# A hybrid pool and window-attention layer on 8 cores: first group of six weight units with all token columns in one tile

## The chip, the cores and the metric

The kernel runs on the 8 NeuronCores of one Trainium2 chip (trn2), two dies of four cores. The metric is the device time of the slowest core in microseconds (us). Before the change it is 347.38 us, the median of 3 runs (346.88 to 348.21).

## The reference

One inference step of a one-layer encoder over 2048 prompt frames and 32 sample frames of width 1024, in f32:

```python
n = rmsnorm(x) * norm_mix
xp, q, k, v, gp, ga = split(n @ w_in)            # 512 | 512 | 128 | 128 | 1024 | 1024
q, k = rope(q), rope(k)                          # first 16 of 64 dims of each head
pool = pool_mix(xp) * pool_scale                 # trailing means over 2/4/8/16 frames, then 128 -> 256 per group
attn = banded_attention(q, k, v, sinks)          # 8 query heads, 2 key heads, own chunk of 64 and the one before
h = x + (sigmoid(gp) * pool + sigmoid(ga) * (attn @ w_attn_up)) @ w_out
h = h + square(relu(rmsnorm(h) @ w_up)) @ w_down # 1024 -> 4096 -> 1024
y = rmsnorm(h) * norm_final
```

The last keys, values and pool inputs are outputs too.

## The kernel before, in words

Each core owns 256 prompt frames and 4 sample frames (N = 260 columns) and holds activations with features on the 128 partitions, as 8 tiles (k = 0 to 7) of 128 features. Keys, values and pool inputs also need the 64 frames before its own and the other 28 sample frames: 352 columns (XC) for k and v, 292 for xp. The 92 side columns come as an array of their own, `x_beside`.

The weights are cut into units, each a strip of 128 output features over 1024 inputs (128 x 1024 f32, 512 KB). `UNITS` (lines 65 to 72) lists them in the order in which TensorE (PE) takes them: q0 to q3, gp0, k, v, xp0 to xp3, gp1 to gp7, ga, ao, out, 32 up, 32 down. PE multiplies in fp32r, so that each f32 operand is split into a high and a low part: ScalarE (ACT) writes the high part as a rounded copy, VectorE (DVE) the low part as the difference. Each tile of 128 inputs takes three matmuls: high x high, high x low, low x high (lines 325 to 327).

A unit is loaded by SyncE's DMA queue (SP) into one of 7 `raw` buffers, split into one of 5 `wsplit` buffers, multiplied into a PSUM bank, and read from it by ACT or DVE. Each engine runs one list of instructions in order. The function `step(u)` of ACT and of DVE holds what these do when unit u is multiplied; a table of unit numbers (`SCORES_AT`, `POOLED_AT`, `SUM_AT` and others, lines 92 to 97) puts the attention, the pooling and the norm's parts into that list. Semaphores join the engines.

The norm of x is applied late: PE multiplies gained but unnormed x, and what leaves PSUM is multiplied by 1/rms (`rms_x`).

The beginning, which the change touches:

- The first group (`HEAD`) is the four q units. Their weights come by tile k (`head`, line 304), each with the tile of x (line 305). ACT splits both (lines 655, 656), DVE takes the low parts (lines 869, 870), and PE adds tile k into the four banks with 12 matmuls (`head_products`, lines 343, 346, 349).
- GpSimd (POOL) squares x and adds the squares (lines 908, 911) beside that.
- The side columns are gained, split, squared and added apart (`gain_side`, `side_high`, `side_low`, `square_side`, `add_squares_side`).
- gp0, k and v follow as ordinary units. After gp0 PE sums the squares over partitions (line 400), ACT takes the root (line 531), DVE the reciprocal (line 725).
- POOL multiplies the rotary tables by 1/rms (line 918), then turns q0 to q3 and k (lines 923, 925). DVE fetches the partner rows by a shuffle (line 732) and adds (lines 742, 745, 746). The sums land in `qbuf`, ordered by chunk, head, frame, and in `kT`.
- The first scores (`scores(0)`, line 428) stand on PE behind xp3 (unit 10) and wait for `kT`.

## Time and profile before

| what | value |
|---|---|
| time, median of 3 runs (lowest to highest) | 347.38 us (346.88 to 348.21) |
| span of the profiled execution, slowest core (6) | 343.7 us |
| spans of the 8 cores | 342.2 to 343.7 us |
| PE busy | 321.8 us (94%) |
| DVE busy | 226.4 us (66%) |
| ACT busy | 173.8 us (51%) |
| POOL busy | 56.9 us (17%) |
| DMA moved | 57.83 MB, mean 168 GB/s |

The profiled execution has no time of its own beside its span; 347.38 less 343.7 leaves 3.7 us around the span. How busy PE is over the span, in 40 slices of 8.6 us, and the granted clock:

```
PE   7979989899999999999999999999999999999920
PEclk9999999999999999999999999999999999999975
```

PE is nearly full from the seventh slice on, and DMA is far from full there. What is not full lies in the first 80 us, and in the last 15, which hold the final norm and the stores.

### The profile page before, as it was taken

To read this page: it belongs to the slowest core of one execution; us is meant where nothing else is said; L and a number is where in the kernel's file an instruction comes from. 1 tells how busy PE (TensorE), PEld (TensorE's weight loads), DVE (VectorE), ACT (ScalarE), POOL (GpSimd) and SP (SyncE) were. 2 spreads that over 40 slices of the span, in tenths; PEclk is the share of its full clock that TensorE was granted. 3 is DMA by queue.
4 is the path that set the end of the run, shared out by engine and by line. 5 is a ranking of instruction groups with operands and counts; after the bars stand their busy time and mean duration, and the time that the engine had idled before them with its cause. 6 is when DMAs were issued, how large, how long until landed. Compare 5 with 4: busy or idle time off the path is not lost.

```text
span 343.7 us, 6384 instructions; the slowest of 8 cores (342.2 to 343.7 us)
## 1 busy us (share of the span) xinstructions
PE 321.8 (94%) x2585; PEld 315.3 (92%) x2585; DVE 226.4 (66%) x345; ACT 173.8 (51%) x316; POOL 56.9 (17%) x80
## 2 busy tenths in 40 slices
PE   7979989899999999999999999999999999999920
PEld 7869989789999999999999999999999999999920
DVE  2799899777578879868666666666445544554060
ACT  4557545765445648666555555555344434443010
POOL 3752668885000000000000000000000000000020
PEclk9999999999999999999999999999999999999975
DMA  6998946322547757738655555555555555500028
GB/s 142 284 297 221 317 160 209 125 101 70 162 156 219 210 183 215 214 125 230 205 179 183 186 183 185 181 186 182 186 185 184 186 185 183 182 3 2 0 46 79
DMA packets 20941, 57.83 MB, mean 168 GB/s; under 512 B 2992, under 2 KB 6544, under 8 KB 20912
## 3 DMA queue, kind: packets, MB, share of 16 engines
q1 hardware_dynamic: 17856, 56.12, 51.7%
q10 hardware_dynamic: 3056, 1.31, 3.1%
q8 instruction: 20, 0.33, 0.4%
q14 instruction: 9, 0.07, 0.1%
HBM read 56.13 MB, written 1.39 MB: 167 GB/s over the span
## 4 chain that ended last, share of the span: by engine, by line
PE 74%; POOL 7%; DVE 5%; DMA 4%; ACT 3%; issue 3%; SPq 2%; DVEq 0%; ACTq 0%; POOLq 0%
PE prod L325 24%; PE prod L327 24%; PE prod L326 24%; DMA xT<-x 2%; DMA raw<-weights 2%; DVE wsplit L683 2%; POOL window_sums L941 1%; DVE nL L693 1%; POOL diff L943 1%; ACT wsplit L503 1%; POOL diff L946 1%; POOL poolL L948 1%; DVE hT L888 1%; DVE rms_f L881 1%; POOL partner L923 1%
## 5 line engine op out<-in xcount | busy, mean ns | idle before, releaser
L503 ACT ACTIVATE wsplit<-raw 128x1024 fp32r<-128x1024 f32 (+2 forms) x110 | 110.3, 1004 | 104.9 <-PE prod L327 88.1
L683 DVE TENSOR_TENSOR wsplit<-raw,wsplit 128x1024 fp32r<-128x1024 f32 (+2 forms) x110 | 131.3, 1194 | 38.8 <-PE prod L327 29.9
L325 PE MATMUL prod<-nH,wsplit 128*128 128x260 f32 (+2 forms) x432 | 125.4, 290 | 1.6 <-DVE wsplit L683 1.6
L326 PE MATMUL prod<-nL,wsplit 128*128 128x260 f32 (+2 forms) x432 | 123.7, 286 | 0.0
L327 PE MATMUL prod<-nH,wsplit 128*128 128x260 f32 (+2 forms) x432 | 123.5, 286 | 0.0
L325 PEld LDWEIGHTS prod<-nH,wsplit 128*128 128x128 f32 x432 | 81.7, 189 | 3.4 <-DVE wsplit L683 1.8
L327 PEld LDWEIGHTS prod<-nH,wsplit 128*128 128x128 f32 x432 | 82.1, 190 | 0.0
L326 PEld LDWEIGHTS prod<-nL,wsplit 128*128 128x128 f32 x432 | 81.7, 189 | 0.1
L325 PE MATMUL prod<-hidH,wsplit 128*128 128x260 f32 x256 | 72.4, 283 | 0.0
L327 PE MATMUL prod<-hidH,wsplit 128*128 128x260 f32 x256 | 72.3, 283 | 0.0
L326 PE MATMUL prod<-hidL,wsplit 128*128 128x260 f32 x256 | 72.1, 282 | 0.0
L325 PEld LDWEIGHTS prod<-hidH,wsplit 128*128 128x128 f32 x256 | 48.2, 188 | 0.0
L327 PEld LDWEIGHTS prod<-hidH,wsplit 128*128 128x128 f32 x256 | 48.1, 188 | 0.0
L326 PEld LDWEIGHTS prod<-hidL,wsplit 128*128 128x128 f32 x256 | 48.1, 188 | 0.0
L955 POOL TENSOR_TENSOR hT<-hT,rms_f 128x520 f32<-128x520 f32 (+1 forms) x2 | 2.5, 1256 | 249.9 <-DVE rms_f L881 249.9
L836 DVE SCALAR_TENSOR_TENSOR relu<-prod,rms_h 128x260 f32<-128x260 f32 x32 | 13.7, 428 | 18.2 <-PE prod L327 18.2
L683 DVE TENSOR_TENSOR hidL<-relu,hidH 128x260 fp32r<-128x260 f32 x32 | 13.7, 429 | 7.0 <-ACT relu L628 7.0
L325 PE MATMUL prod<-midH,wsplit 128*128 128x260 f32 x64 | 18.1, 283 | 0.0
L326 PE MATMUL prod<-midL,wsplit 128*128 128x260 f32 x64 | 18.1, 282 | 0.0
L327 PE MATMUL prod<-midH,wsplit 128*128 128x260 f32 x64 | 18.0, 282 | 0.0
L841 DVE TENSOR_TENSOR hT<-hT,prod 128x260 f32<-128x260 f32 (+1 forms) x9 | 3.5, 395 | 21.6 <-PE prod L327 21.6
L627 ACT ACTIVATE hidH<-relu 128x260 fp32r<-128x260 f32 x32 | 13.1, 408 | 2.6 <-DVE relu L836 2.3
(162 smaller groups left out, 376.8 us busy)
## 6 DMA issues: line engine op xcount, KB each, us to landing
raw<-weights SPq DMA_DIRECT2D x94, 512.0 KB, 4.4
raw<-weights SPq DMA_DIRECT2D x8, 320.0 KB, 2.8
raw<-head SPq DMA_DIRECT2D x8, 256.0 KB, 6.5
xT<-x SPq DMA_DIRECT2D x8, 130.0 KB, 6.0
y<-hT ACTq DMA_DIRECT2D x3, 130.0 KB, 4.6
y<-hT ACTq DMA_DIRECT2D x2, 195.0 KB, 7.2
x_side<-x_beside SPq DMA_DIRECT2D x1, 368.0 KB, 9.6
rope<-tables SPq DMA_DIRECT2D x1, 352.0 KB, 11.8
```

The lines of the kernel that those rows point to most:

```text
L325: nc.tensor.matmul(out, wh, high, start=first, stop=False)
L326: nc.tensor.matmul(out, wh, low, start=False, stop=False)
L327: return nc.tensor.matmul(out, wl, high, start=False, stop=last)
L503: return nc.scalar.activation(out, in_, ACT.Copy, scale=scale)
L627: nc.scalar.activation(hidH[:, m, :], relu[:, m % 2, :], ACT.Square).then_inc(s_fH.sem, 1)
L683: return tt(out, x, f(high), ALU.subtract)
L693: stt(out=nL[:, k, lo:lo + N], in0=src[:, k, :], scalar=gain[:, k:k + 1], in1=f(nH[:, k, lo:lo + N]), op0=ALU.mult, op1=ALU.subtract).then ...
L836: stt(out=relu[:, m % 2, :], in0=bank(kind, m), scalar=0.0, in1=rms_h[:, :], op0=ALU.max, op1=ALU.mult).then_inc(s_relu.sem, 1)
L841: tt(hT[:, m, cols], hT[:, m, cols], bank(kind, m)[:, cols], ALU.add).then_inc(s_down.sem, 1)
L881: nc.vector.reciprocal(r, r).then_inc(s_r.sem, 1)
L888: tt(out, out, r.unsqueeze(1).to_broadcast([P, hi - lo, HALF_N]), ALU.mult).then_inc(s_y[eng].sem, 1)
L923: tt(pair, pair, rope[:, 1, lo:hi], ALU.mult)
```

## The change

- The first group holds six units: q0 to q3, k and v. Their weights come by tile k as one contiguous block (`head[k]`, 384 KB), the first in two halves. They have buffers of their own (`head_raw`, `head_split`), so that SP loads the following units without waiting for the group.
- x comes with its side columns in one tile of 352 columns (176 KB), the first four tiles on ACT's DMA queue, the others on SP's. All that was done apart for the side columns is gone.
- q goes to the four `prod` banks, k to `turned`, v to `mixed`, and gp0, now the unit behind the group, to bank 0 of `score`, a seventh bank.
- ACT squares x and DVE adds the squares (352 columns each); POOL does neither. PE sums the squares in the middle of gp0. DVE multiplies the rotary tables by 1/rms, in place of POOL.
- `partner` has five buffers. DVE shuffles q0 to q3 ahead of the reciprocal, k behind it, and adds the turned ones at units 7, 8 and 9.
- `qbuf` has the four heads innermost, so that one instruction writes all 260 columns of a head at a step of 16 bytes. The attention's output is written into `attH` and `attL` with the heads innermost in the source.
- There are 10 matmuls of warm-up in place of 9.

```diff
-MIXER = [("q", m, 0) for m in range(NJ)] + [("gp", 0, 0), ("k", 0, 0), ("v", 0, 0)]
+MIXER = [("q", m, 0) for m in range(NJ)] + [("k", 0, 0), ("v", 0, 0), ("gp", 0, 0)]
...
-HEAD = 4
+HEAD = NJ + KV
+FIRST_PARTS = [(0, HEAD_W // 2), (HEAD_W // 2, HEAD_W)]
 RAW = 7
 SPLIT = 5
+X_AHEAD = 5
+X_BY_ACT = 4
...
-FIRST_BANKS = 3
-SIDE = XC - N
...
-SUM_AT, ROOT_AT, INVERT_AT, ROTATE_AT, VALUES_TURNED_AT = 4, 2, 2, 4, 8
+VALUES_TURNED_AT = 8
+ROTATE_AT = {7: [0, 1], 8: [2], 9: [3, 4]}
...
-WARM_UP = 9
+WARM_UP = 10
...
-        xT = own("xT", [P, KD, N])
-        x_side, side = own("x_side", [P, KD, SIDE]), own("side", [P, KD, SIDE])
-        side_sq = own("side_sq", [P, KD, SIDE])
...
+        head_split = nc.alloc_sbuf_tensor_at("head_split", [P, KD, 2, HEAD_W], F32R, offset=at_head_split)
+        xT = own("xT", [P, KD, XC])
...
-        partner, v_normed = own("partner", [P, 2, XC]), own("v_normed", [P, XC])
-        qbuf = own("qbuf", [P, NJ * N])
+        qbuf = own("qbuf", [P, N, NJ])
...
+            if p < BANKS:
+                return prod[p][:, 0:hi - lo]
             if p < FIRST_BANKS:
-                return (score[:, 0, 0:N], turned[:, 0:N], mixed[:, 0:N])[p]
-            return prod[p % BANKS][:, 0:hi - lo]
+                return (turned, mixed, score[:, 0, :])[p - BANKS][:, 0:hi - lo]
+            return prod[(p - FIRST_BANKS) % BANKS][:, 0:hi - lo]
...
-                elif u >= RAW:
-                    sp.wait_ge(*s_headL.at(KD - 1))
...
             for k in range(KD):
-                sp.dma_start(head_raw[:, k, :], head[:, k, :]).then_inc(head_in[k], 16)
-                sp.dma_start(xT[:, k, :], x[:, k, :]).then_inc(x_in[k], 16)
-            sp.dma_start(x_side[:, :, :], x_beside).then_inc(side_in, 16)
+                parts = FIRST_PARTS if k == 0 else [(0, HEAD_W)]
+                for part, (lo, hi) in enumerate(parts):
+                    done = head_first_in if part else head_in[k]
+                    sp.dma_start(head_raw[:, k, lo:hi], head[k, :, lo:hi]).then_inc(done, 16)
+                if k >= X_BY_ACT:
+                    sp.dma_start(xT[:, k, :], x[k]).then_inc(x_in[k], 16)
             for u in range(HEAD, len(UNITS)):
                 load_unit(u)
-                if u == HEAD + 1:
+                if u == HEAD + 2:
...
+                    pe.wait_ge(*s_headH.at(k, 0))
                     pe.wait_ge(*s_nH.at("x", k))
                     for u in range(HEAD):
-                        nc.tensor.matmul(bank(*PRODUCTS[u]), part(u, 0), high, start=first, stop=False)
-                    pe.wait_ge(*s_headL.at(k))
+                        if (k, u) == (0, HEAD // 2):
+                            pe.wait_ge(*s_headH.at(0, 1))
+                        nc.tensor.matmul(bank(*PRODUCTS[u]), weight(u, 0), nH[:, k, columns(u)], start=first, stop=False)
+                    pe.wait_ge(*s_headL.at(k, 0))
                     for u in range(HEAD):
-                        nc.tensor.matmul(bank(*PRODUCTS[u]), part(u, 1), high, start=False, stop=False)
+                        if (k, u) == (0, HEAD // 2):
+                            pe.wait_ge(*s_headL.at(0, 1))
+                        nc.tensor.matmul(bank(*PRODUCTS[u]), weight(u, 1), nH[:, k, columns(u)], start=False, stop=False)
                     pe.wait_ge(*s_nL.at("x", k))
                     for u in range(HEAD):
-                        ins = nc.tensor.matmul(bank(*PRODUCTS[u]), part(u, 0), low, start=False, stop=last)
+                        ins = nc.tensor.matmul(bank(*PRODUCTS[u]), weight(u, 0), nL[:, k, columns(u)], start=False, stop=last)
...
+            def tokens_of(rows, lo, hi):
+                return qbuf[rows, lo:hi, :].rearrange("p n j -> p (n j)")
...
-                    row_tiles(u, 0, KD)
-                if u == SUM_AT:
-                    pe.wait_ge(*s_acc_x.at())
-                    pe.wait_ge(*s_acc_side.at())
-                    sum_squares("x", acc[:, :]).then_inc(s_sum.sem, 1)
+                    if u == HEAD:
+                        row_tiles(u, 0, KD // 2)
+                        pe.wait_ge(*s_acc_x.at(KD - 1))
+                        sum_squares("x", acc[:, :]).then_inc(s_sum.sem, 1)
+                        row_tiles(u, KD // 2, KD)
...
+            def square_x(k):
+                if k >= X_AHEAD:
+                    act.wait_ge(*s_acc_x.at(max(k - X_AHEAD, 1)))
+                nc.scalar.activation(x_squares[:, k % X_AHEAD, :], xT[:, k, :], ACT.Square).then_inc(s_sq_x.sem, 1)
...
+                copy(attH[:, :, c * CH:c * CH + w].rearrange("p j n -> p n j"),
+                     mixed[:, 0:NJ * w].rearrange("p (n j) -> p n j", j=NJ)).then_inc(s_aH.sem, 1)
...
+            act.dma_start(xT[:, 0, :], x[0]).then_inc(x_in[0], 16)
             act.dma_start(vec[:, :], vectors).then_inc(vec_in, 16)
+            for k in range(1, X_BY_ACT):
+                act.dma_start(xT[:, k, :], x[k]).then_inc(x_in[k], 16)
             act.wait_ge(start, 1)
             nc.scalar.activation(warm[:, 0:1], eps, ACT.Sqrt)
             act.wait_ge(vec_in, 16)
             for k in range(KD):
-                act.wait_ge(head_in[k], 16)
-                act.wait_ge(x_in[k], 16)
-                copy(head_split[:, k, 0, :], head_raw[:, k, :]).then_inc(s_headH.sem, 1)
-                gained_high("x", k)
+                parts = FIRST_PARTS if k == 0 else [(0, HEAD_W)]
+                for part, (lo, hi) in enumerate(parts):
+                    act.wait_ge(head_first_in if part else head_in[k], 16)
+                    copy(head_split[:, k, 0, lo:hi], head_raw[:, k, lo:hi]).then_inc(s_headH.sem, 1)
+                    if part == 0:
+                        act.wait_ge(x_in[k], 16)
+                        gained_high("x", k)
+                square_x(k)
             split_high(HEAD)
-            side_high()
-            square_side()
-            for u in range(len(UNITS)):
+            split_high(HEAD + 1)
+            for i in range(NJ):
+                qk_copy(i)
+            root("x")
+            qk_copy(NJ)
+            for u in range(HEAD + 2, HEAD + SPLIT):
+                split_high(u)
+            for u in range(HEAD, len(UNITS)):
...
-            def gain_side():
-                dve.wait_ge(side_in, 16)
-                tt(side[:, :, :], x_side[:, :, :], g_mix.unsqueeze(2).to_broadcast([P, KD, SIDE]), ALU.mult).then_inc(s_side.sem, 1)
-            def side_low():
-                dve.wait_ge(*s_sideH.at())
-                low(nL[:, :, 0:HALO], side[:, :, 0:HALO], nH[:, :, 0:HALO])
-                low(nL[:, :, HALO + N:XC], side[:, :, HALO:SIDE], nH[:, :, HALO + N:XC]).then_inc(s_sideL.sem, 1)
-            def add_squares_side():
-                dve.wait_ge(*s_sq.at("x", "side"))
-                for n in (4, 2):
-                    link(tt(side_sq[:, 0:n, :], side_sq[:, 0:n, :], side_sq[:, n:2 * n, :], ALU.add))
-                tt(acc[:, 0:HALO], side_sq[:, 0, 0:HALO], side_sq[:, 1, 0:HALO], ALU.add)
-                tt(acc[:, HALO + N:XC], side_sq[:, 0, HALO:SIDE], side_sq[:, 1, HALO:SIDE], ALU.add).then_inc(s_acc_side.sem, 1)
+            def add_square_x(k):
+                dve.wait_ge(*s_sq_x.at(k))
+                if k >= 2:
+                    dve.wait_ge(*s_acc_x.at(k - 1))
+                before = x_squares[:, 0, :] if k == 1 else acc[:, :]
+                tt(acc[:, :], before, x_squares[:, k % X_AHEAD, :], ALU.add).then_inc(s_acc_x.sem, 1)
...
-                if i < NJ:
-                    bring_partners(i + 1)
+                q, pair = qk_raw[:, i, 0:hi - lo], partner[:, i, 0:hi - lo]
                 dve.wait_ge(*s_turn.at(i))
-                if i == NJ:
-                    ins = tt(kT[:, :], q, pair, ALU.add)
-                else:
-                    by_chunk = lambda ap: ap[:, 0:MAIN].rearrange("p (c n) -> p c n", c=CHUNKS)
-                    tt(qC[:, :, i, :], by_chunk(q), by_chunk(pair), ALU.add)
-                    ins = tt(qS[:, i, :], q[:, MAIN:N], pair[:, MAIN:N], ALU.add)
-                ins.then_inc(s_rot.sem, 1)
-                dve.wait_ge(*s_rot.at(i))
+                tt(kT[:, :] if i == NJ else qbuf[:, :, i], q, pair, ALU.add).then_inc(s_rot.sem, 1)
+            def scale_rope():
+                dve.wait_ge(rope_in, 16)
+                tt(rope[:, :, :], rope[:, :, :], rms_x[:, :].unsqueeze(1).to_broadcast([P, 2, XC]), ALU.mult).then_inc(s_rope.sem, 1)
+            def v_out():
+                dve.wait_ge(*s_unit.at(NJ + 1))
+                tt(v_normed[:, :], bank("v", 0), rms_x[:, :], ALU.mult).then_inc(s_vn.sem, 1)
...
-                if u == INVERT_AT:
-                    split_low(u + LOW_AHEAD)
-                    bring_partners(0)
-                    invert("x")
-                    dve.wait_ge(*s_r.at("x"))
...
-            gain_side()
+                if k >= 2:
+                    add_square_x(k - 1)
+            add_square_x(KD - 1)
             split_low(HEAD)
-            side_low()
-            add_squares_side()
+            split_low(HEAD + 1)
             nc.vector.tensor_scalar(nsink[:, :], sinks, -1.0, None, ALU.mult)
-            for u in range(1, len(UNITS)):
+            for i in range(NJ):
+                bring_partners(i)
+            invert("x")
+            split_low(HEAD + 2)
+            dve.wait_ge(*s_r.at("x"))
+            scale_rope()
+            v_out()
+            bring_partners(NJ)
+            split_low(HEAD + 3)
+            for u in range(HEAD, len(UNITS)):
...
-            for k in range(KD):
-                pool.wait_ge(x_in[k], 16)
-                link(tt(sq[:, k, :], xT[:, k, :], xT[:, k, :], ALU.mult))
-                if k >= 1:
-                    before = sq[:, 0, :] if k == 1 else own_acc
-                    add = tt(own_acc, before, sq[:, k, :], ALU.add)
-                    if k < KD - 1:
-                        link(add)
-            add.then_inc(s_acc_x.sem, 1)
-            pool.wait_ge(rope_in, 16)
-            pool.wait_ge(*s_r.at("x"))
-            link(tt(rope[:, :, :], rope[:, :, :], rms_x[:, :].unsqueeze(1).to_broadcast([P, 2, XC]), ALU.mult))
+            pool.wait_ge(*s_rope.at())
```

How this moves the instructions. PE at the second tile of the first group (`score`, `turned`, `mixed`, `prod` are PSUM banks, `nH` and `nL` the high and low part of gained x, `wsplit` here the first group's weights), before:

```order
L343 MATMUL score<-nH,wsplit 128x260
L343 MATMUL turned<-nH,wsplit 128x260
L343 MATMUL mixed<-nH,wsplit 128x260
L343 MATMUL prod<-nH,wsplit 128x260
L346 MATMUL score<-nH,wsplit 128x260
L346 MATMUL turned<-nH,wsplit 128x260
L346 MATMUL mixed<-nH,wsplit 128x260
L346 MATMUL prod<-nH,wsplit 128x260
L349 MATMUL score<-nL,wsplit 128x260
L349 MATMUL turned<-nL,wsplit 128x260
L349 MATMUL mixed<-nL,wsplit 128x260
L349 MATMUL prod<-nL,wsplit 128x260
```

and of the changed kernel:

```order
L365 MATMUL prod<-nH,head_split 128x260 x4
L365 MATMUL turned<-nH,head_split 128x352
L365 MATMUL mixed<-nH,head_split 128x352
L370 MATMUL prod<-nH,head_split 128x260 x4
L370 MATMUL turned<-nH,head_split 128x352
L370 MATMUL mixed<-nH,head_split 128x352
L373 MATMUL prod<-nL,head_split 128x260 x4
L373 MATMUL turned<-nL,head_split 128x352
L373 MATMUL mixed<-nL,head_split 128x352
```

A tile now has 18 matmuls, six of them of 352 columns, where it had 12 of 260.

DVE, the last tiles of the first group and what follows it to the first shuffle, before:

```order
L693 SCALAR_TENSOR_TENSOR nL<-xT,vec,nH 128x260
L699 TENSOR_TENSOR side<-x_side,vec 128x736
L683 TENSOR_TENSOR wsplit<-raw,wsplit 128x1024
L683 TENSOR_TENSOR nL<-side,nH 128x8x64
L683 TENSOR_TENSOR nL<-side,nH 128x8x28
L710 TENSOR_TENSOR side_sq<-side_sq 128x368
L710 TENSOR_TENSOR side_sq<-side_sq 128x184
L711 TENSOR_TENSOR acc<-side_sq 128x64
L712 TENSOR_TENSOR acc<-side_sq 128x28
L875 TENSOR_SCALAR nsink<-vec 128x6
L683 TENSOR_TENSOR wsplit<-raw,wsplit 128x1024 x2
L732 STREAM_SHUFFLE partner<-qk_raw 128x260
```

and of the changed kernel:

```order
L719 TENSOR_TENSOR head_split<-head_raw,head_split 128x768
L728 SCALAR_TENSOR_TENSOR nL<-xT,vec,nH 128x352
L736 TENSOR_TENSOR acc<-acc,sq 128x352 x2
L719 TENSOR_TENSOR wsplit<-raw,wsplit 128x1024 x2
L893 TENSOR_SCALAR nsink<-vec 128x6
L754 STREAM_SHUFFLE partner<-qk_raw 128x260 x4
```

Seven instructions on side columns are gone, each tile has an addition of squares, and all four q shuffles stand together.

DVE from the reciprocal on, before (`gate_p` is gp0's output, `wsplit` 128x1024 the low part of an ordinary unit):

```order
L725 RECIPROCAL rms_x<-rms_x 128x352
L683 TENSOR_TENSOR wsplit<-raw,wsplit 128x1024
L826 TENSOR_TENSOR gate_p<-prod,rms_x 128x260
L683 TENSOR_TENSOR wsplit<-raw,wsplit 128x1024
L732 STREAM_SHUFFLE partner<-qk_raw 128x260
L745 TENSOR_TENSOR qbuf<-qk_raw,partner 128x4x64
L746 TENSOR_TENSOR qbuf<-qk_raw,partner 128x4
```

and of the changed kernel:

```order
L749 RECIPROCAL rms_x<-rms_x 128x352
L719 TENSOR_TENSOR wsplit<-raw,wsplit 128x1024
L765 TENSOR_TENSOR rope<-rope,rms_x 128x704
L769 TENSOR_TENSOR v_normed<-mixed,rms_x 128x352
L754 STREAM_SHUFFLE partner<-qk_raw 128x352
L719 TENSOR_TENSOR wsplit<-raw,wsplit 128x1024
L841 TENSOR_TENSOR gate_p<-score,rms_x 128x260
L719 TENSOR_TENSOR wsplit<-raw,wsplit 128x1024
L805 TENSOR_TENSOR rms_x<-rms_x,cst 128x16
L806 TENSOR_TENSOR xb<-prod,rms_x 128x292
L719 TENSOR_TENSOR wsplit<-raw,wsplit 128x1024
L760 TENSOR_TENSOR qbuf<-qk_raw,partner 128x260 x2
```

The tables' product, v's and k's shuffle stand ahead of the gate, and the first two rotations behind the first pool input.

## Rows read from the trace of the kernel before

**Rows 1.** Spans and mean granted TensorE clock of two cores.
```profile
core 3: 343.3 us, clock 0.978
core 6: 343.7 us, clock 0.982
```

**Rows 2.** Timeline of PE, core 6: start us, duration us, engine, line, what, [idle before].
```profile
6.79 0.42 PE L343 MATMUL mixed<-nH,wsplit 128*128 128x260 f32 x1
...
11.75 0.36 PE L343 MATMUL score<-nH,wsplit 128*128 128x260 f32 x1 [0.49 <-ACT nH L503]
...
24.81 0.39 PE L325 MATMUL prod<-nH,wsplit 128*128 128x260 f32 x1 [1.59 <-DVE wsplit L683]
25.04 0.28 PE L326 MATMUL prod<-nL,wsplit 128*128 128x260 f32 x1
...
27.70 0.28 PE L327 MATMUL prod<-nH,wsplit 128*128 128x260 f32 x1
...
28.58 0.32 PE L326 MATMUL prod<-nL,wsplit 128*128 128x352 f32 x1
...
36.15 0.29 PE L325 MATMUL prod<-nH,wsplit 128*128 128x292 f32 x1
```

**Rows 3.** Timeline of DVE in the first group, core 6.
```profile
5.78 0.69 DVE L683 TENSOR_TENSOR wsplit<-raw,wsplit 128x512 fp32r<-128x512 f32 x1 [5.78 <-ACT wsplit L503]
...
6.39 0.48 DVE L693 SCALAR_TENSOR_TENSOR nL<-xT,vec,nH 128x260 fp32r<-128x260 f32 x1
...
14.68 1.10 DVE L683 TENSOR_TENSOR wsplit<-raw,wsplit 128x512 fp32r<-128x512 f32 x1
...
15.70 0.97 DVE L693 SCALAR_TENSOR_TENSOR nL<-xT,vec,nH 128x260 fp32r<-128x260 f32 x1
```

**Rows 4.** Timeline of POOL in the first group, core 6.
```profile
15.31 1.08 POOL L911 TENSOR_TENSOR acc<-acc,sq 128x260 f32<-128x260 f32 x1
```

**Rows 5.** Timeline of ACT, core 6: splits that waited for a DMA.
```profile
10.57 0.63 ACT L503 ACTIVATE wsplit<-raw 128x512 fp32r<-128x512 f32 x1 [2.68 <-DMA xT<-x]
...
19.57 0.63 ACT L503 ACTIVATE wsplit<-raw 128x512 fp32r<-128x512 f32 x1 [3.68 <-DMA xT<-x]
...
22.44 1.06 ACT L503 ACTIVATE wsplit<-raw 128x1024 fp32r<-128x1024 f32 x1 [1.83 <-DMA raw<-weights]
```

**Rows 6.** The same, core 0.
```profile
11.31 0.63 ACT L503 ACTIVATE wsplit<-raw 128x512 fp32r<-128x512 f32 x1 [2.61 <-DMA xT<-x]
```

**Rows 7.** Stretches, core 6: length, PE PEld DVE ACT POOL busy, clock, DMA share, GB/s.
```profile
5.00:10.00 5.00, 4.13 (x19) 3.86 (x19) 2.67 (x4) 2.06 (x4) 2.44 (x3) 1.00 0.87 143
20.00:25.00 5.00, 3.12 (x21) 2.49 (x20) 4.73 (x6) 3.17 (x7) 1.98 (x3) 1.00 0.91 297
```

**Rows 8.** The same columns, a stretch of core 0.
```profile
15.00:20.00 5.00, 5.00 (x34) 5.00 (x33) 5.00 (x6) 1.44 (x4) 4.53 (x7) 0.74 0.96 274
```

**Rows 9.** Timeline of PE, core 5, around its longest wait.
```profile
12.23 0.49 PE L343 MATMUL score<-nH,wsplit 128*128 128x260 f32 x1 [2.02 <-ACT nH L503]
...
15.74 0.28 PE L346 MATMUL score<-nH,wsplit 128*128 128x260 f32 x1
```

**Rows 10.** Timeline of DVE after the first group, core 6.
```profile
29.47 2.33 DVE L725 RECIPROCAL rms_x<-rms_x 128x352 f32<-128x352 f32 x1
31.83 1.23 DVE L683 TENSOR_TENSOR wsplit<-raw,wsplit 128x1024 fp32r<-128x1024 f32 x1
...
40.18 0.41 DVE L745 TENSOR_TENSOR qbuf<-qk_raw,partner 128x256 f32<-128x256 f32 x1
```

**Rows 11.** Timeline of POOL, core 6.
```profile
40.37 0.83 POOL L923 TENSOR_TENSOR partner<-partner,rope 128x260 f32<-128x260 f32 x1 [1.73 <-DVE partner L732]
```

**Rows 12.** Timeline of PE, core 6, at the first scores.
```profile
50.72 0.72 PE L428 MATMUL score<-kT,qbuf 64*128 64x128 f32 x8 [0.94 <-DVE kT L742]
```

**Rows 13.** The same, core 3: xp0's first matmul and the first scores.
```profile
35.08 0.29 PE L325 MATMUL prod<-nH,wsplit 128*128 128x292 f32 x1
...
50.47 0.72 PE L428 MATMUL score<-kT,qbuf 64*128 64x128 f32 x8 [1.67 <-DVE kT L742]
```

148 lines of the change are left out of this document (70 added, 78 removed).

## The prediction

> **What bounds the kernel now.** I read the page's busy shares first. PE is busy 94% of the span and nearly without a gap after the first quarter, with DMA half idle there, so only time that PE loses in the first 80 us can be won. The cores end within 1.5 us of each other; I follow core 6, the slowest [rows 1].
>
> The timeline of PE gives its pace. In gp0 the matmuls of 260 columns start 0.121 us apart (22 steps from 25.04 to 27.70), those of 352 columns 0.161 us apart (47 steps from 28.58 to 36.15) [rows 2]. At 6.79 one of 260 columns takes 0.42 us instead of 0.28: there the array still runs at 1.2 GHz, not 2.4 [rows 2].
>
> From 11.75, the third tile's start, to 36.15, xp0's start, are 24.4 us. The work in it is 6 tiles x 12 x 0.121 = 8.7, gp0 24 x 0.121 = 2.9, k and v 48 x 0.161 = 7.7, and the sum of squares some 0.3: 19.6. So 4.8 us are lost, 1.6 of them at gp0, which waits for its low part [rows 2]. Most of the rest is DVE. With POOL at work beside it [rows 4] the low part of a tile's weights takes 1.10 us and that of x 0.97, where the same two took 0.69 and 0.48 in the first tile [rows 3]. That is about 1.9 us a tile, started one behind the other, against 1.45 us of matmuls; five tiles lose 2.4.
>
> Ahead of this lie late tiles. The third tile's split waited until 10.57 for its DMA [rows 5], and core 6 got 143 GB/s from 5 to 10 us, against 297 from 20 to 25 [rows 7].
>
> At the other end of the change, the first scores wait 0.94 us for kT, and start 50.72 - 36.15 = 14.57 us after xp0 [rows 12, 2].
>
> **The first group: six units.** The matmuls stay the same in number and columns; k and v's are moved to where PE waits. A tile costs 12 x 0.121 + 6 x 0.161 = 2.42 us. Three engines must keep up with that.
>
> - DVE: low part of 768 columns, between 0.69 for 512 [rows 3] and 1.23 for 1024 [rows 10], say 0.96; x's low part 0.48 x 352/260 = 0.65; the new addition, by the 0.41 for 256 columns [rows 10], 0.55. Together 2.16, below 2.42, as POOL has nothing to do there now. At the contended prices (1.10 and 0.97, scaled) it would be 3.5 and DVE the bound; I exclude that, since POOL's next work waits for the scaled tables.
> - ACT: 0.85 for the weights (between 0.63 for 512 and 1.06 for 1024 [rows 5]), and two passes over 352 columns at about 0.5: 1.9.
> - DMA: a tile is 384 + 176 = 560 KB, where it was 256 + 130 = 386. The group needs 4480 KB in place of 3088. Before, 3088 KB of tiles were in at 19.57, and with x's side columns and gp0's weights 3968 KB at 22.44 [rows 5]. At 297 GB/s [rows 7] another 512 KB takes 1.8 us: the last tile is in at 24.2, gp0's weights at 26.0, xp0's at 27.8.
>
> The second tile decides the start. The first two are 1120 KB, nearly the 1158 KB of three tiles before, which were in at 10.57, with PE following at 11.75 [rows 5, 2]. Wider splits add 0.3: PE starts the second tile at 12.05. The first tile, 18 matmuls from about 6.2 on (some three steps ahead of the one at 6.79), is over by then even at the slow clock, at 6.2 + 4.84 = 11.0. Its second half of weights, x1 to x3 on the other queue and the tenth warm-up matmul have the same cover.
>
> From 12.05 the seven tiles run at PE's pace: 7 x 2.42 = 16.9, to 28.95. The last tile is needed at 12.05 + 14.5 - 1.5 = 25.1 and in at 24.2. gp0 finds its weights split at 26.0 + 1.06 + 1.23 = 28.3. Then gp0 2.9 and the sum 0.3: xp0 starts at 32.15, where it started at 36.15. **First term: -4.0.** Its bounds are those of the second tile: if it is early, PE never waits (first rival), if it is late and cold, 2.5 less is won (second rival).
>
> **From the group to the first scores.** What was on POOL and in four waits is now on DVE, in one list, and kT stands at its end. From the reciprocal on DVE has: reciprocal 2.33, six low parts of units (8 to 13) at 1.23 = 7.4 [rows 10], the tables' product (704 columns) 0.9, and twelve small ones (v, k's shuffle, gate, the mask, three pool inputs, four rotations, kT) at 0.41 to 0.55 = 5.0: 15.6. The reciprocal can start some 2.4 after the group's end (half of gp0 1.45, the sum 0.3, the root as one ACT pass 0.6), so kT is ready about 18.0 after it. POOL's rotations, ten at some 0.83 [rows 11] from 7 on, end at 15 and are not last. PE is at the scores after gp0 and the sum 3.2, four xp units of 24 x 0.121 x 292/260 = 3.25, and v's transposes, an estimated 0.6: 16.8. The wait is then 1.2 where it was 0.94, and the scores start 14.8 after xp0 by this count. Unseen waits within the list come on top; core 3, where DVE was later, had 50.47 - 35.08 = 15.39 [rows 13]. I take 15.2, a loss of 0.6, with bounds 0 (DVE finds everything ready) and 2.9 (four low parts beside POOL's rotations at 1.10/0.69 of 1.23, so 0.73 more each [rows 3]). A late DVE also delays xp1 or xp2 by their low parts, but that is the same lateness, paid once. Nothing absorbs it: from the first scores to the end core 3 took 343.3 - 50.47 = 292.8, core 6 293.0, though core 3 had waited 0.7 longer [rows 1, 12, 13]. **Second term: +0.6.**
>
> **Edits at nothing.** The seventh bank frees nothing that PE waited for. POOL reaches its pooling some 1 us earlier against xp0; core 3's rows say that this chain has slack. Attention copies with heads innermost: bounds 0 and twice their 0.4 us (below, last rival); they stand off PE's path, so nothing. Nothing changes behind unit 22.
>
> **Sum.** -4.0 + 0.6 = -3.4 on the span of 343.7: 340.3. The 3.7 us between that span and the median stay: 344.0.
>
> **Rivals.**
>
> First, the early stretch gets fast. Nothing shows why 5 to 10 us gave 143 GB/s; before, tiles were read as pieces of 2 KB and 1 KB strewn over the arrays, now each is one block like the units that came at 297. Then the second tile is there before PE has done the first, and only the clock costs: start 6.2, 8 x 2.42 = 19.4 of matmuls, and 2.4 for a first tile at the slow clock: group's end 28.0, xp0 31.2, so -4.95 + 0.6, 343.0; with the clock up at once, 340.6. I put it at 342. Against it: the tiles after 10 us had the old layout and came quickly.
>
> Second, starved and slow. On core 0 the third tile came at 11.31 [rows 6], and its granted clock fell to 0.74 from 15 to 20 us [rows 8]. Core 5's PE waited 2.02 us, ran its next matmul at 0.49 us and was fast again only at 15.74 [rows 9]: 3.5 us at 1.2 GHz, which costs 1.75. The changed kernel's first tile may be done at 8.5 and then PE waits 3.5 us, longer than core 5's. The slowest core decides. Then xp0 is 0.75 + 1.75 later: -1.5 + 0.6, 346.5. Core 6 itself went through a wait of 0.49 at full pace, which is why this is not my first case. The Trainium skill (TensorE: Matmul & The Clock Gate, Part 1) says that half rate is the default and that an idle array falls back to it; by that rule this rival holds on every core that waits long, and the trace agrees for core 5.
>
> Third, slower than before: bytes. The group cannot end before 4480 KB are in. If the 1392 KB beyond the 3088 of 19.57 came at 143 GB/s, the last tile would be in at 29.6, the group end at 33.5, xp0 start at 36.7: +0.55 + 0.6, 348.5. It decides from a last tile at 28.5, a rate of 160. For it: rows 7 show that rate once. Against it: only ahead of 10 us.
>
> Fourth, strides. Four rotations and ten attention copies now write at steps of 16 bytes and more, of which this trace has no example. Twice 0.41 for each: 1.6 on kT's chain, up to 1 more in the attention: 346.5. The Trainium skill (SBUF — State Buffer, Door 1: The DMA port swizzle) speaks for it: accesses that leave a 16-byte line each time pay a penalty. No row here shows one.
>
> **Numbers.** Forecast 0.45, first rival 0.22, second 0.20, third 0.06, fourth 0.07. A run tells 0.5% from no change: faster is below 345.6, slower above 349.1. Faster: 0.43 + 0.22 + 0.05 + 0.03 = 0.73. Slower: 0.02 of the third, 0.01 elsewhere. The forecast's own range is 342.8 to 345.2. The range starts at 341.2, inside the first rival, and ends at 346.6, which takes in most of the second and fourth.
>
> **What would show it.** DVE's tile of about 2.2 us with no long ones; PE steps of 2.42 us from the second tile to gp0 without waits; the second tile's split at 10.5 and no slow stretch behind it; group's end at 29; no wait at gp0; xp0 at 32; scores 15.2 after xp0, with a wait on kT of 1.0 to 1.6. I am wrong if DVE or DMA keeps PE waiting from tile to tile, if the clock falls in the group on the slowest core, or if xp1 or xp2 waits by more than 1 us.

## The result, and the profile after

The changed kernel takes 349.45 us, the median of 4 runs (349.12 to 349.59); beside it, the kernel before took 347.47 us (4 runs, 346.88 to 348.21). The ratio is 1.0047, with a 95% interval of 1.0028 to 1.0067: slower, by 2.0 us from median to median and by 1.6 by the ratio, where 344.0 was forecast and 346.6 was the end of the range. The profiled execution took 349.48 us by itself, with these spans [rows 1 for before]:

```profile
core 3: 340.6 us, clock 0.981
...
core 7: 347.7 us, clock 0.963
```

Inside the group of six units the engines keep the pace that was forecast. Timeline of DVE, core 7, one tile; its columns are those of rows 2:

```profile
16.47 0.96 DVE L719 TENSOR_TENSOR head_split<-head_raw,head_split 128x768 fp32r<-128x768 f32 x1
17.34 0.58 DVE L728 SCALAR_TENSOR_TENSOR nL<-xT,vec,nH 128x352 fp32r<-128x352 f32 x1
17.84 0.52 DVE L736 TENSOR_TENSOR acc<-acc,sq 128x352 f32<-128x352 f32 x1
```

The start of the group is another matter. The first tile on PE, the second tile's split on ACT, and a stretch with the columns of rows 7, all of core 7:

```profile
7.38 0.72 PE L365 MATMUL prod<-nH,head_split 128*128 128x260 f32 x4 [2.12 <-ACT nH L531]
8.03 0.84 ACT L531 ACTIVATE head_split<-head_raw 128x768 fp32r<-128x768 f32 x1
5.00:10.00 5.00, 2.88 (x16) 2.72 (x15) 2.70 (x5) 3.51 (x7) 0.00 (x0) 0.80 0.92 230
```

The second tile was there when ACT came to it at 8.03. From 5 to 10 us the core got 230 GB/s (220 to 248 on the eight cores), where 143 had been read before (core 6). What set the start of the second tile was PE itself: it began the first tile at 7.38, was at half clock from 8.0 to 11.4, and went on to the second tile at 11.38 without a wait.

Timeline of PE, core 7, in place of rows 2 and 12: second tile, end of the group, xp0, the first scores and what follows them, and a wait that was not there before:

```profile
11.38 0.66 PE L365 MATMUL prod<-nH,head_split 128*128 128x260 f32 x4
...
28.18 0.28 PE L345 MATMUL score<-nH,wsplit 128*128 128x260 f32 x1
...
31.67 0.30 PE L345 MATMUL prod<-nH,wsplit 128*128 128x292 f32 x1
...
44.99 0.30 PE L347 MATMUL prod<-nH,wsplit 128*128 128x292 f32 x1
49.46 1.24 PE L454 MATMUL score<-kT,qbuf 64*128 64x128 f32 x8 [4.17 <-DVE kT L760]
50.63 0.58 PE L345 MATMUL prod<-nH,wsplit 128*128 128x260 f32 x1
51.01 0.42 PE L346 MATMUL prod<-nL,wsplit 128*128 128x260 f32 x1
...
87.76 0.65 PE L485 MATMUL mixed<-prT,vW 128*64 128x256 f32 x4 [1.52 <-ACT prT L531]
```

A tile of DVE is 2.06 us, seven tiles of PE last 28.18 - 11.38 = 16.8 us (2.40 each), without a wait. xp0 starts at 31.67, between 30.42 and 32.05 on the eight cores; before, it started between 34.63 and 36.49, so that it comes 4.1 us earlier on the mean of the cores, and on core 6 by itself. But the first scores, 14.57 us behind xp0 before (core 6), start 17.80 behind it on every core, and the 0.94 us of waiting for kT are now 4.17. The new wait at 86 stands on four cores (1.3 to 1.5 us); on the others it is 0.2 us or nothing. The matmuls behind the first scores take 0.42 us: the array runs at 1.2 GHz. The stretches of core 7, to be read like rows 7 (the granted clock is the third number from the end):

```profile
45.00:50.00 5.00, 0.83 (x7) 0.59 (x7) 4.78 (x6) 1.06 (x1) 4.94 (x8) 0.90 0.64 162
50.00:55.00 5.00, 5.00 (x28) 4.78 (x25) 3.17 (x5) 2.00 (x11) 2.43 (x4) 0.50 0.29 99
```

Half clock lasts 6.8 us on seven cores (49.0 to 55.8 on core 7) and 3.4 on core 3. On cores 1 and 2 a second spell of 3.4 us stands behind the wait at 86. Core 2:

```profile
88.90:92.30 3.40, 3.40 (x19) 3.40 (x17) 1.42 (x2) 0.00 (x0) 0.00 (x0) 0.50 0.52 171
```

Where the time ended, by the last sum of squares, PE's last work, first core 6 before, then core 7 of the changed kernel:

```profile
329.11 0.71 PE L497 MATMUL score<-sq,ones 128*128 128x130 f32 x4 [0.91 <-ACT sq L541]
```

```profile
330.61 0.71 PE L525 MATMUL score<-sq,ones 128*128 128x130 f32 x4 [0.91 <-ACT sq L566]
```

The 1.5 between them are xp0 31.67 - 36.15 = -4.5; scores 17.80 - 14.57 = +3.2 behind it; and from there to this row 281.2 - 278.4 = +2.8, which is 1.5 for the wait at 86 and 1.2 for the clock. The first to the fifth scores took 26.4 us on core 7, 25.0 to 26.4 on all cores, 25.15 before. So of the 3.4 us that 6.8 us at half clock cost, a third arrived on core 7: before, PE had waited for ACT on this stretch, and it now found those operands ready. On the cores that were last at this row (0 before, 329.45; 2 after, 331.5) the difference is 2.05, as in the medians: xp0 31.41 - 36.49 = -5.1, scores behind it +3.2, and +3.9 from there, of which 0.9 come with the first spell of half clock, 1.5 with the wait at 86 and 1.6 with the second spell.

What follows it is the same work, and the landing of the stores of y: 14.1 to 14.7 us before, 12.9 to 18.0 after, and 11.7 to 17.7 in the kernels below. It went long or short in kernels that do not differ there, and the time around the span is 1.8 us (349.48 - 347.7), in later runs of the kernel before as well (346.22 beside 344.4). The profiled execution before was thus probably some 1.9 us faster than its median, and "the 3.7 around the span" were two things in one: 1.8 around it, and these 1.9. Where spans are compared, I stop at PE's last row.

Why kT is late shows where DVE and POOL are laid side by side, core 7. DVE (compare rows 10):

```profile
31.01 2.35 DVE L749 RECIPROCAL rms_x<-rms_x 128x352 f32<-128x352 f32 x1 [1.37 <-ACT rms_x L556]
...
38.87 0.72 DVE L805 TENSOR_TENSOR rms_x<-rms_x,cst 128x16 f32<-128x16 f32 x1
39.62 0.46 DVE L806 TENSOR_TENSOR xb<-prod,rms_x 128x292 f32<-128x292 f32 x1
...
46.27 1.53 DVE L719 TENSOR_TENSOR wsplit<-raw,wsplit 128x1024 fp32r<-128x1024 f32 x1
47.72 1.33 DVE L760 TENSOR_TENSOR qbuf<-qk_raw,partner 128x260 f32<-128x260 f32 x1
48.90 0.51 DVE L760 TENSOR_TENSOR kT<-qk_raw,partner 128x352 f32<-128x352 f32 x1
```

and POOL (compare rows 11):

```profile
37.82 1.73 POOL L937 TENSOR_TENSOR partner<-partner,rope 128x260 f32<-128x260 f32 x1
39.52 0.74 POOL L939 TENSOR_TENSOR qk_raw<-qk_raw,rope 128x260 f32<-128x260 f32 x1
...
45.54 1.18 POOL L937 TENSOR_TENSOR partner<-partner,rope 128x352 f32<-128x352 f32 x1
46.68 1.90 POOL L939 TENSOR_TENSOR qk_raw<-qk_raw,rope 128x352 f32<-128x352 f32 x1
```

A product on POOL takes 0.74 us, or 1.73 where DVE makes a low part beside it. The mask's product on 16 columns takes 0.72: it starts at 38.87 and ends at 39.59, as the POOL product of 37.82 does (39.55). The low part of 46.27 waits out the product that ends at 46.72, POOL's next one then waits out the low part, and the rotation of 47.72 waits out that. The xb product beside them, which reads one operand from PSUM, keeps its 0.46. DVE needs 18.4 us from the reciprocal to kT, where 15.6 were counted.

The kernel before showed these prices behind its group too, core 6:

```profile
34.71 1.62 POOL L923 TENSOR_TENSOR partner<-partner,rope 128x260 f32<-128x260 f32 x1
44.33 0.69 DVE L783 TENSOR_TENSOR rms_x<-rms_x,cst 128x16 f32<-128x16 f32 x1
```

### The profile page after: what moved, and what is told of

It reads as the page before. It is cut to its first block, busy times and chain, and to the rows that moved or that the text cites. A ratio compares the mean times of both kernels' runs of the same rounds, so it can differ in the third digit from the quotient of the medians.

```text
span 347.7 us, 6343 instructions; the slowest of 8 cores (340.6 to 347.7 us)
## 1 busy us (share of the span) xinstructions
PE 321.5 (92%) x2587; PEld 316.7 (91%) x2587; DVE 222.8 (64%) x341; ACT 176.1 (51%) x320; POOL 43.6 (13%) x64
## 4 chain that ended last, share of the span: by engine, by line
PE 72%; DVE 8%; SPq 5%; POOL 5%; DMA 4%; issue 2%; ACT 1%; DVEq 0%; ACTq 0%
PE prod L345 23%; PE prod L347 23%; PE prod L346 23%; DMA raw<-weights 4%; DVE wsplit L719 3%; POOL window_sums L955 2%; SPq L324 2%; DVE qbuf L760 1%; SPq L318 1%; POOL diff L957 1%; SPq L326 1%; POOL diff L960 1%; SPq L331 1%; DVE hT L915 1%; DVE rms_f L908 1%
## 5 line engine op out<-in xcount | busy, mean ns | idle before, releaser
L531 ACT ACTIVATE wsplit<-raw 128x1024 fp32r<-128x1024 f32 (+1 forms) x100 | 102.9, 1034 | 92.8 <-PE prod L347 90.9
L719 DVE TENSOR_TENSOR wsplit<-raw,wsplit 128x1024 fp32r<-128x1024 f32 (+1 forms) x100 | 119.9, 1199 | 30.3 <-PE prod L347 29.8
L345 PE MATMUL prod<-nH,wsplit 128*128 128x260 f32 (+1 forms) x408 | 118.7, 291 | 0.0
L346 PE MATMUL prod<-nL,wsplit 128*128 128x260 f32 (+1 forms) x408 | 117.3, 288 | 0.0
L347 PE MATMUL prod<-nH,wsplit 128*128 128x260 f32 (+1 forms) x408 | 117.0, 287 | 0.0
L345 PEld LDWEIGHTS prod<-nH,wsplit 128*128 128x128 f32 x408 | 78.2, 192 | 1.6 <-issue 0.6
L347 PEld LDWEIGHTS prod<-nH,wsplit 128*128 128x128 f32 x408 | 78.7, 193 | 0.0
L346 PEld LDWEIGHTS prod<-nL,wsplit 128*128 128x128 f32 x408 | 78.3, 192 | 0.0
```

Source lines behind the costliest of these rows:

```text
L345: nc.tensor.matmul(out, wh, high, start=first, stop=False)
L346: nc.tensor.matmul(out, wh, low, start=False, stop=False)
L347: return nc.tensor.matmul(out, wl, high, start=False, stop=last)
L531: return nc.scalar.activation(out, in_, ACT.Copy, scale=scale)
L719: return tt(out, x, f(high), ALU.subtract)
```

## The experiments

Ratios are to the kernel before on the same chip, with their 95% interval.

**First set: strides, POOL, or the clock?** q buffer and attention copies as before, with one instruction for the sample columns behind kT:

```diff
...
-                tt(kT[:, :] if i == NJ else qbuf[:, :, i], q, pair, ALU.add).then_inc(s_rot.sem, 1)
+                if i == NJ:
+                    tt(kT[:, :], q, pair, ALU.add).then_inc(s_rot.sem, 1)
+                    tt(qS, qk_raw[:, 0:NJ, MAIN:N], partner[:, 0:NJ, MAIN:N], ALU.add).then_inc(s_rot.sem, 1)
+                else:
...
+                    tt(qC[:, :, i, :], by_chunk(q), by_chunk(pair), ALU.add).then_inc(s_rot.sem, 1)
...
```

> The changed kernel with the old q buffer (chunk, head, frame): each q rotation is one write of 256 contiguous-by-64 columns, the 16 sample columns of all heads follow behind kT in one instruction, and the attention copies have heads outermost again. Theory S (strides are the lateness): four rotations fall from 1.07-1.33 us to 0.41, DVE's list from the reciprocal to kT from 18.4 to about 15.5 us, PE's wait for kT from 4.2 to about 1.3, first scores about 15 after xp0, and the stretch at half clock behind the wait goes. Theory P (POOL): POOL's last product ended at 48.58 and kT started at 48.90, so kT cannot come more than 0.4 earlier; wait 3.8 or more, the clock still falls, rotations are short but DVE then idles ahead of kT. Time: under P 349.0 (348.5 to 349.5); under S 344 if all of it is kept, but POOL's pooling then still ends near 82 us, and ScalarE waits for it ahead of the probabilities' copy at 85; if that wait (1.5 now) grows by what is won, the time stays at 348 to 349 even under S.

Measured: 1.0017 (1.0002 to 1.0033). Scores 17.45 behind xp0: 0.35 earlier, as theory P has it, whose reason is wrong all the same, since DVE did not idle ahead of kT: its rotations stayed at 0.93 to 1.14 though they were contiguous. The stride was the smaller part of their length. The time fell by more, by 1.0 (1.0047 to 1.0017). One reason is that this run has the attention copies head by head again as well. They stand ahead of the copy of the probabilities for which PE waits at 86. ACT in the kernel before (core 6), in the changed one (core 7) and here (core 7):

```profile
82.96 0.36 ACT L503 ACTIVATE attH<-mixed 128x256 fp32r<-128x256 f32 x1
85.61 0.58 ACT L503 ACTIVATE prT<-turned 128x512 f32<-128x512 f32 x1
```

```profile
84.02 0.61 ACT L531 ACTIVATE attH<-mixed 128x256 fp32r<-128x256 f32 x1
87.13 0.58 ACT L531 ACTIVATE prT<-turned 128x512 f32<-128x512 f32 x1
```

```profile
83.72 0.36 ACT L530 ACTIVATE attH<-mixed 128x256 fp32r<-128x256 f32 x1
86.37 0.58 ACT L530 ACTIVATE prT<-turned 128x512 f32<-128x512 f32 x1
```

From the one to the other it takes 2.65 us, 3.11 with the strides, and 2.65 again: 0.46 us of the new wait are the strided attention copies. The longest wait at 86 is 1.05 here, 1.52 in the changed kernel.

POOL without the q heads' second product:

```diff
-                tt(pair, pair, rope[:, 1, lo:hi], ALU.mult)
-                q = qk_raw[:, i, 0:hi - lo]
-                tt(q, q, rope[:, 0, lo:hi], ALU.mult).then_inc(s_turn.sem, 1)
+                ins = tt(pair, pair, rope[:, 1, lo:hi], ALU.mult)
+                if i == NJ:
+                    q = qk_raw[:, i, 0:hi - lo]
+                    ins = tt(q, q, rope[:, 0, lo:hi], ALU.mult)
+                ins.then_inc(s_turn.sem, 1)
```

> The changed kernel, but POOL leaves out the second product (q times cosine) of the four q heads, so q is wrong and POOL's work ahead of kT falls from ten instructions to six (13.4 us busy to about 8). DVE's list is the same, with its strided writes. Theory S: DVE is the last, kT comes where it came, less what less contention gives (0 to 0.8 us): wait 3.4 to 4.2. Theory P: POOL is the last; without it DVE's own list ends earlier only if it waited for POOL; the rotations of 41.26 on had no idle before them, so P expects under 1 us too, unless the two slow each other (theory C, contention): then DVE's low parts beside POOL (1.34 to 1.53) fall to 1.23 and the strided writes below 1.1, together 1.5 to 2.5 us earlier. POOL's pooling starts up to 5 us earlier, so the later wait of 1.5 us at 85 is gone in every theory. Time: S 347.5, C 346.

Measured: 0.9958 (0.9941 to 0.9975), scores 16.75 behind xp0, 1.05 earlier. The wait at 86 shrank to 0.6 us or less on seven cores, and was 1.3 on core 5. That is theory C's time (346), with less won at the scores than its 1.5 to 2.5. Both edits together:

> Both of the last two: contiguous q buffer and POOL without the second product of the q heads. DVE's list is 15.5 and POOL is done early, so every theory has kT 3 us earlier or more, wait about 1 us, scores 14.8 to 15.3 after xp0, no stretch at half clock behind it, and no wait at 85. That is the time that the forecast asked for, 344.0, or 343 if the early stretch as measured (xp0 0.4 earlier) is counted. If it stays above 346, something behind the scores that neither theory names takes the gain.

Measured: 0.9983 (0.9966 to 1.0000), scores 16.50 behind xp0, 1.3 earlier where all theories asked for 3. All were wrong in size; neither edit had taken POOL away from the first half of the list, where its six remaining products ran. One row of it, timeline of DVE on core 3, gives a rotation with contiguous columns and no POOL instruction to wait for:

```profile
44.78 0.41 DVE L764 TENSOR_TENSOR qbuf<-qk_raw,partner 128x256 f32<-128x256 f32 x1
```

The waiting time of PE filled with work:

```diff
+                    pe.wait_ge(*s_root.at("x"))
+                    for _ in range(18):
+                        nc.tensor.matmul(squares_sum[:, 0:P], ones[:, :], ones[:, :], start=True, stop=True)
                     pe.wait_ge(*s_rot.at(NJ))
```

> The changed kernel, with 18 products of 128 columns of ones (0.21 us each at full clock, 3.8 us together, result unused) in TensorE's queue ahead of the wait for kT. The wait for kT is as long, but TensorE is busy in it. If the half clock of 49 to 56 us comes from this idle time, it goes on every core: 3.4 us less on cores with 6.8 us of it, 1.7 on core 3; but then TensorE comes earlier to the probabilities at 85, whose copy ScalarE makes only behind POOL's pooling, and the wait of 1.5 there takes it back wholly or in part. Time 346.2 if nothing takes it back, 349 if all. If the clock falls all the same, the idle time was not its cause and the time stays at 349.5.

Measured: 1.0010 (0.9992 to 1.0027). Stretches of core 7:

```profile
45.00:50.00 5.00, 4.80 (x45) 4.49 (x45) 4.53 (x7) 1.06 (x1) 4.94 (x8) 1.00 0.51 147
50.00:55.00 5.00, 5.00 (x43) 5.00 (x44) 4.52 (x10) 3.19 (x13) 4.13 (x5) 1.00 0.42 125
```

The clock stays at 1.00 on every core and the scores are as late as ever (17.84): the half clock came from the idle array. The second scores followed the first after 6.6 us (8.1 to 9.4 in the changed kernel), but only 1.3 arrived in the time: the rest went into waits for ACT, and the way from the fourth scores to the fifth grew from 4.9 to 5.7 us (core 7).

**Second set: the wait at 86, the order, and POOL at rest.** ACT's pooled copies later:

```diff
-POOLED_AT = [10, 12, 14, 16]
+POOLED_AT = [11, 13, 16, 19]
```

> The changed kernel with ScalarE's copies of the pooled rows at steps 11, 13, 16 and 19 in place of 10, 12, 14 and 16, nothing else. In the changed kernel ScalarE stands at step 16 until POOL's last pooling is ready (81.9 us) and TensorE then waits 1.5 us at 86 for the copied probabilities. Theory L (the late pooling is a second toll): this wait goes, and with it the second fall of the clock at 88 on two cores: 1.5 to 3 us less on cores that had it, ratio to the kernel before about 1.000 in place of 1.0047. Theory N (the wait only moves to where attention or the gates need POOL): same time as the changed kernel. The wait for kT (4.2) and the half clock behind it stay in both.

Measured: 0.9999 (0.9985 to 1.0013), theory L. The wait for kT was 4.2 us on every core as in the changed kernel, and half clock behind it lasted 6.8 us on four cores and 3.4 on the other four. The waits of PE between 40 and 92 us, core 7 (total, times, longest), are one where the changed kernel had two:

```profile
PE score L454 <- DVE kT L760: 4.2, 1, 4.2
```

POOL's last pooling ended at 81.9 in the changed kernel (core 7):

```profile
81.11 0.79 POOL L960 TENSOR_TENSOR diff<-diff,xb 128x280 f32<-128x280 f32 x1
```

and at 79.7 before. ACT, in one list, stood at step 16 until then, and the copy of the probabilities behind it (87.13) was late for PE.

Later scores, with the pooled copies later as well:

```diff
-SCORES_AT = [10, 12, 13, 15, 16]
-PROBS_LAG, VALUES_LAG = 3, 4
-POOLED_AT = [10, 12, 14, 16]
+SCORES_AT = [11, 12, 14, 15, 17]
+PROBS_AT, VALUES_AT = [14, 15, 17, 18, 19], [15, 16, 18, 19, 20]
+POOLED_AT = [11, 13, 16, 19]
...
```

> The changed kernel with the pooled copies at 11, 13, 16, 19 and the attention's scores after steps 11, 12, 14, 15, 17 in place of 10, 12, 13, 15, 16 (probabilities turned at 14, 15, 17, 18, 19, values at 15, 16, 18, 19, 20). Unit 11, 24 products of 0.121 us, 2.9 us, now stands ahead of the first scores and fills most of the 4.2 us wait; 1.1 to 1.3 us should stay. If the half clock of 6.8 us came from 4.2 us of idling, it goes on most cores, as with the filler products. Expected: 2.9 us of wait, 1.7 to 3.4 of half clock, 1.5 at 86: 6 us or more less than the changed kernel, ratio to before 0.988 (0.984 to 0.993). Rival: DVE, which makes low part 12 before kT, is then late for unit 12 and the wait only moves behind kT; or POOL's pooling, which starts at the same absolute time, is late for the attention projection; ratio then 0.995 to 1.000.

Measured: 0.9945 (0.9920 to 0.9969), faster than both kernels. The ratio lies between the range given (0.984 to 0.993) and the rival's (0.995 to 1.000). The wait for kT was 1.4, as expected, but a new one of 1.6 to 2.7 stood ahead of the second scores, only one unit behind the first, and the clock fell behind it on core 4 (3.4 us) and on core 5 (6.8).

Rotations ahead of two low parts:

```diff
-ROTATE_AT = {7: [0, 1], 8: [2], 9: [3, 4]}
+ROTATE_AT = {7: [0, 1], 8: [2, 3, 4]}
...
+                for i in ROTATE_AT.get(u, []):
+                    rotate(i)
                 if u + LOW_AHEAD < len(UNITS) and u != UNIT["up", 0, 0]:
                     split_low(u + LOW_AHEAD)
...
-                for i in ROTATE_AT.get(u, []):
-                    rotate(i)
```

> The changed kernel, but DVE makes the rotations of step 8 (third and fourth q head and k) ahead of the low part of unit 12, and those of step 7 ahead of unit 11's: two low parts (1.5 us each, beside POOL) now stand behind kT and POOL has them not beside its products. List theory: kT comes 2 x 1.5 = 3.0 us earlier less what POOL then lacks: its ten products need 9 to 10 us uncontended from 35.0, so k's end at 44.5 to 46 and kT at 45 to 46.5, wait 0.3 to 1.5 in place of 4.2, and the clock stays up on most cores. Ratio to before about 0.992. Rival: POOL is last at once (its products end past 47 in any order): wait 2.5 or more, ratio 0.999 or more. In either case the wait at 86 for pooling, which needs POOL free at about 48.5 and now gets it some 3 us earlier, should stay near 1.5 or fall.

Measured: 1.0016 (0.9998 to 1.0034). Scores came 15.84 behind xp0, 2.0 earlier, with a wait of 2.2, which neither theory had (0.3 to 1.5, or 2.5 and more). DVE now did wait for POOL, core 0:

```profile
46.25 0.53 DVE L760 TENSOR_TENSOR kT<-qk_raw,partner 128x352 f32<-128x352 f32 x1 [0.68 <-POOL qk_raw L939]
```

But from the first scores to the fifth it now took 27.2 us on every core (25.0 to 26.4 in the changed kernel): both low parts were still to be made, and attention waited for ACT in five places. Of the 2.0 us won at the scores 1.1 arrived (1.0047 to 1.0016); work put behind kT came back as other waits.

POOL at rest. The kernel makes only the five products of the partner rows, on 4 columns, leaves the other five out (the expectation has all ten on 4 columns; q and k are wrong either way), and holds the pooling back until kT is made:

```diff
-                tt(pair, pair, rope[:, 1, lo:hi], ALU.mult)
-                q = qk_raw[:, i, 0:hi - lo]
-                tt(q, q, rope[:, 0, lo:hi], ALU.mult).then_inc(s_turn.sem, 1)
+                tt(pair[:, 0:4], pair[:, 0:4], rope[:, 1, lo:lo + 4], ALU.mult).then_inc(s_turn.sem, 1)
+            pool.wait_ge(*s_rot.at(NJ))
```

> The changed kernel, with POOL's ten products of the rotation done on 4 columns only (q and k are then wrong), and its pooling held back until kT is made: DVE's list from the reciprocal to kT runs with POOL idle, strided writes and all. The forecast's count was 15.6 us (low parts 1.23, rotations 0.41); the changed kernel had 18.4. Contention theory: the low parts beside POOL (1.21 to 1.53) are all 1.2, strided rotations 0.5 to 0.6, mask product 0.16 for 0.72: list 15.8 to 16.3, scores 15.2 to 15.5 after xp0. Stride theory: rotations stay near 1.0 to 1.1 each, list 17.5 or more, scores 17 after xp0. The time of the kernel: wait 1.5 in place of 4.2, but pooling starts at the same time as before the edit or 2 us earlier, so the wait at 86 may grow: ratio 0.996 to 1.001.

Measured: 0.9873 (0.9853 to 0.9892). Timeline of DVE, core 0:

```profile
31.37 2.35 DVE L749 RECIPROCAL rms_x<-rms_x 128x352 f32<-128x352 f32 x1 [1.37 <-ACT rms_x L556]
...
37.87 1.22 DVE L719 TENSOR_TENSOR wsplit<-raw,wsplit 128x1024 fp32r<-128x1024 f32 x1
39.00 0.17 DVE L805 TENSOR_TENSOR rms_x<-rms_x,cst 128x16 f32<-128x16 f32 x1
39.20 0.46 DVE L806 TENSOR_TENSOR xb<-prod,rms_x 128x292 f32<-128x292 f32 x1
...
43.13 0.62 DVE L760 TENSOR_TENSOR qbuf<-qk_raw,partner 128x260 f32<-128x260 f32 x1
...
45.55 0.51 DVE L760 TENSOR_TENSOR kT<-qk_raw,partner 128x352 f32<-128x352 f32 x1
```

The same list, strided writes and all, takes 46.06 - 31.37 = 14.7 us, less than was counted and than the 15.8 to 16.3 expected; the ratio too lies below the range given. Scores start 14.08 behind xp0, with 0.5 us of waiting, and the clock stays up. So 3.7 of the 18.4 us are what POOL's products beside the list cost it. A strided write costs 0.62 where the contiguous one costs 0.41, 0.2 each.

**Third set: a version that beats both.** One edit of it alone, unit 8's split ahead of the root (ACT) and the reciprocal (DVE):

```diff
+            split_high(HEAD + 2)
             root("x")
             qk_copy(NJ)
-            for u in range(HEAD + 2, HEAD + SPLIT):
+            for u in range(HEAD + 3, HEAD + SPLIT):
...
+            split_low(HEAD + 2)
             invert("x")
-            split_low(HEAD + 2)
```

> The changed kernel with one edit: unit 8 is split ahead of the root and of the reciprocal, in time in which ScalarE (1.5 us) and DVE (1.4 us) waited for the sum of squares. The list from the reciprocal to kT loses one low part of 1.16 us; POOL's products start 1.1 earlier. List theory: kT and the first scores 1.0 to 1.1 earlier against xp0 (16.7 to 16.8, was 17.8), wait 3.1 to 3.2. Rival: POOL is what DVE's rotations wait for, or the split delays the reciprocal by its own length: 17.5 or more. The clock still falls behind the wait, and the wait at 86 grows by what POOL's pooling does not come earlier (it does come 1.1 earlier, so it should stay 1.5). Ratio to before about 1.001 to 1.002, against 1.0047 of the changed kernel.

Measured: 1.0000 (0.9975 to 1.0025), scores 16.88 behind xp0, 0.9 earlier. Later scores alone, spaced as before, with a fifth gate ahead of the first projection and the pooled copies at 11, 13, 16, 19:

```diff
-SCORES_AT = [10, 12, 13, 15, 16]
+SCORES_AT = [11, 13, 14, 16, 17]
...
-POOLED_AT = [10, 12, 14, 16]
+POOLED_AT = [11, 13, 16, 19]
...
-GATES_FIRST = 4
+GATES_FIRST = 5
```

> The changed kernel with later scores alone (steps 11, 13, 14, 16, 17, five gates ahead of the first projection, pooled copies at 11, 13, 16, 19); strides and the split as in the changed kernel. Compared with the first set of later scores (0.9945), scores 0 and 1 now have two units between them, so the wait of 1.8 to 2.3 us for the exponentials goes; the wait of 1.5 for kT stays. Ratio 0.989 if the clock then stays up, 0.993 if it still falls behind the 1.5.

Measured: 0.9913 (0.9890 to 0.9935). The clock stayed up behind the wait of 1.4 on all eight cores; another of 1.0 to 1.8 stood ahead of the third scores. All of it together, with the q buffer as before:

> The changed kernel with the first group untouched, and four edits behind it: the q buffer as in the kernel before (four writes of 256 columns, the sample columns in one instruction behind kT); unit 8's split made ahead of the root (ScalarE) and of the reciprocal (DVE), where both stood idle; scores after steps 11, 13, 14, 16, 17 with a fifth attention gate ahead of the first projection, so that values are still ready; pooled copies at 11, 13, 16, 19. Expected: kT 0.35 earlier by the strides and 1.1 by the split, so at xp0 + 16.4 instead of 17.8; unit 11 keeps TensorE busy until xp0 + 16.4: no wait over 0.3 for kT, no half clock anywhere behind 20 us, no wait over 0.5 for exponentials or copied probabilities. From the first scores of the kernel before to its end were 292.4 to 293.1 us with unit 11 behind them; the span here is xp0 (31.5) + 13.5 + 2.9 + 292.8 - 2.9 = 337.8 to 339: ratio to before 0.984 (0.980 to 0.989). Rival: DVE, busy without a gap from 30 to 60 us, hands its lateness on whatever stands in the list (as when rotations came first), and a new wait of 1.5 us or more shows between 50 and 90: ratio 0.990 or more.

Measured: 0.9888 (0.9855 to 0.9921), 343.18 beside 347.07 us. Waits of PE, core 7, 40 to 92 us:

```profile
PE score L453 <- ACT columns L592: 1.2, 1, 1.2
PE mixed L484 <- ACT prT L530: 0.8, 1, 0.8
```

No wait for kT is left. The rival was right that one would show behind it: the third scores, one unit behind the second, wait 1.2 us, up to 1.8 on other cores, and cores 3 and 6 fall to half clock there for 3.4 us, where none had been expected. The ratio is at the edge of the range given (0.980 to 0.989).

**The account closed.** Filler products and later pooled copies together:

> The changed kernel with both tolls taken away and the wait left: the 18 products of ones ahead of the wait for kT (TensorE busy in it, clock up) and ScalarE's pooled copies at 11, 13, 16, 19 (no wait at 86). What stays against the kernel before is the first term as measured, -4.1 us, and 3.2 us of longer wait for kT (17.8 against 14.6 behind xp0): -0.9, ratio 0.9975 (0.995 to 0.999), and from the first scores to the end 292.5 to 293.5 us on every core, as before. If the account misses a part, those 292.5 are 294 or more, or the ratio is above 1.000 as with either edit alone (1.0010 and 0.9999).

Measured: 0.9937 (0.9910 to 0.9964): -2.2 us instead of -0.9, outside the range given. The first to the fifth scores took 23.5 us on every core, 1.6 less than before the change (25.15), and no wait of 0.4 us or more is left between 45 and 92 us. With the filler alone they took 24.7 on five cores and 25.7 on three; the rest came with the later pooled copies. So the kernel before seems to have paid for ACT standing at POOL's pooling too (its ACT waited 2.3 and 2.6 us for the second and third pooling, core 6), and the account had not counted that; the kernel before with later copies was not run. With it, -0.9 is -2.5.

## Why the prediction was wrong

- **First term, -4.0.** The size came out: 4.1 us on the mean of the cores, and on core 7 second tile at 11.38 (12.05 forecast), group's end 28.18 (28.95), gp0 and sum 3.5 (3.2), xp0 31.67 (32.15). The steady part is right: 2.40 a tile (2.42), DVE's tile 2.06 (2.16), with nothing on POOL beside it, as argued. The start is partly luck. The forecast had the second tile's weights arrive late and be split at 10.5; they were there at 8.03, with 230 GB/s where core 6 before had 143, as in the first rival. But PE began the first tile at 7.38 and not at 6.2, since ACT stood until 6.23 (by the profile for the gain vectors' DMA), and worked on it for 4.0 us, mostly at half clock. Two misses of opposite sign made 11.38 of the 12.05 forecast. On six of the eight cores PE found the second tile ready; on cores 3 and 4 it waited 0.8 and 0.9 us for it.
- **The start of the reciprocal.** It began 2.83 us after the group's end, where 2.4 was counted: the sum of squares was taken at 0.3, and the root started 0.79 after its matmuls did (29.63 to 30.42). That is 0.4 of the lateness of kT.
- **Second term, +0.6: the step that failed.** It was +3.2. kT was ready 21.2 us after the group's end, where 18.0 was counted. The count "from the reciprocal on DVE has 15.6" took every instruction at its uncontended price, although POOL's ten products stand beside five of the low parts and all rotations. In the first group the prediction had read this very effect from rows 3 and 4, and had struck it out there because POOL was idle; behind the group it kept it as a bound of 2.9 and took 0.6. Only low parts were in that bound; with rotations and the mask product it is 3.7, less 0.9 by which the uncontended count of 15.6 was too long (14.7 with POOL at rest).
- **"POOL's rotations, ten at some 0.83 from 7 on, end at 15 and are not last."** They ended 48.58 - 28.18 = 20.4 after the group. Rows 11 came from a stretch in which POOL waited for DVE between products, so that they rarely met; its first product there took 1.62. The change made both engines busy at once.
- **"Nothing absorbs it", and the clock.** A longer wait was priced at its own length. It cost 3.2 as a wait and 0.5 to 1.2 more on the cores with 6.8 us of half clock. Core 3 before had waited 1.67 and was granted 0.50 from 51.8 to 55.2, and lost 0.3 by it to PE's last row (278.7 us from its first scores, 278.4 on the others); the prediction read its wait in rows 13 and not its clock. A spell of 3.4 us behind the first scores was nearly absorbed by waits for ACT in both kernels; one of 6.8 no longer was, and neither was the second spell of 3.4 on cores 1 and 2.
- **"This chain has slack" (POOL's pooling).** Not enough. k's product ended 13.0 us behind xp0 before and 16.9 after, and ACT handed the lateness on as 1.3 to 1.5 us at 86 on four cores. Later pooled copies took this wait away (ratio 0.9999).
- **Fourth rival, strides.** Its direction was right, its price not: 0.2 us for each write instead of 0.41, 0.35 of the 3.2. The attention copies went from 0.36 to 0.61 on ACT. That "they stand off PE's path, so nothing" failed too: 0.46 us of the wait at 86 are theirs.
- **The other bound.** That DVE "finds everything ready", 0 us, is what the kernel with POOL at rest showed: 14.08 behind xp0, and by its ratio 343.0 us, 1 us below the forecast.

A rule that would have said so stands in the Trainium skill (SBUF — State Buffer, SBUF: two separate sides): a DVE instruction with two SBUF inputs and a GpSimd instruction that reads SBUF exclude each other, and the loser waits for the whole of the other. The trace agrees, as far as its rows go: 0.74 became 1.73 beside a low part, 0.17 became 0.72, and the instruction with one input in PSUM kept 0.46.

What stays open is which spell of half clock a wait brings. After the same wait of 4.2 us it was 6.8 us on seven cores and 3.4 on one in the changed kernel, and 6.8 on four and 3.4 on four with later pooled copies; after 3.1 to 3.3 us, none on some cores, 3.4 or 6.8 on others; after 1.3 to 1.5 at 86, 3.4 on two cores and none on two; after 1.4 for kT, none on any of eight in one kernel. The times carry this scatter.

## What to carry to other kernels

Ask of each instruction moved from one of two engines to the other not only what it costs there, but what the other still does in that time: two engines that hold each other up are one resource, and a list is to be counted for both together. Price a longer wait of TensorE with the half clock behind it, and follow every chain (here POOL's pooling) that starts behind the same engine's work. Of what was tried here, a late operand was best met by giving TensorE the next independent unit ahead of it: scores one unit later, with the pooled copies later too, made the changed kernel 4.7 us faster (1.0047 to 0.9913), 1.7 of it by the pooled copies alone (0.9999); putting work from ahead of the operand behind it made 1.1, a difference that the two intervals do not quite separate.

## What the runs showed of the hardware

- DVE and POOL: a low part of 1024 columns takes 1.22 us alone and up to 1.53 beside POOL; a POOL product of 260 columns 0.74 alone and 1.73 beside a low part; the list of DVE 14.7 and 18.4.
- Writing 260 f32 columns at steps of 16 bytes took DVE 0.62 us, 256 contiguous ones 0.41. ACT's copy of 256 columns from PSUM with the heads innermost, each head's columns far apart in the target, took 0.61, head by head 0.36.
- The granted clock fell to 0.50 for 3.4 or 6.8 us behind waits of PE of 4.2 us, and did not on any core where the array ran products of ones in the same time. The 6.8 us cost 0.5 to 1.2 us from the first to the fifth scores.
- From PE's last row to the end, with the same instructions, it took 11.7 to 18.0 us.
